# Turning the second layer's input with a transposing DMA instead of TensorE

## The edit

The 16 identity matmuls of a tile and the two copies go. SyncE issues one transposing DMA for each tile, from `xn1` to the tile's columns of `R1`, and what waited for the copies waits for its semaphores `h1_in`. Banks 6 and 7 are free, so the output projection rotates through eight banks instead of six. At the stage's end the four `glu(0, tg)` follow one another on each engine.

```diff
     for n in range(16):
         for dg in range(4):
-            f.add(("o0", n, dg), turn(0, 6))
-            if n >= 2 and dg == 1:
-                f.add(("t1", n - 2, 0), 6)
-                f.add(("t1", n - 2, 1), 7)
+            f.add(("o0", n, dg), turn(0, 8))
...
-    for n, tgs in ((14, (3, 2)), (15, (1, 0))):
-        f.add(("t1", n, 0), 6)
-        f.add(("t1", n, 1), 7)
-        for tg in tgs:
-            glu(0, tg)
+    for tg in (3, 2, 1, 0):
+        glu(0, tg)
...
# TensorE
-            def turn_next(n):
-                T.wait_ge(xn1_done, n + 1)
-                turn_tile(("t1", n), xn1[n % 2])
             def glu(c, tg):
                 if c == 0:
-                    wait_turned(("t1", 4 * (3 - tg) + 3))
+                    for j in range(2):
+                        T.wait_ge(h1_in[j], 32 * (4 - tg))
...
-                    if n >= 2 and dg == 1:
-                        turn_next(n - 2)
...
# ScalarE (VectorE alike, with its own half)
-            def turn_next(n):
-                i = 15 - n
-                b, f, d = FL["t1", n, 0]
-                A.wait_ge(full[b], f)
-                A.activation(out=R1[:, 0:8, i * 128:(i + 1) * 128],
-                             in_=banks[b].bitcast(BF16).rearrange("p (a b) -> p a b", a=8),
-                             func=AF.Copy).then_inc(drained[b], 1)
...
                 if n >= 2:
-                    b, f, d = FL["t1", n - 2, 1]
-                    A.wait_ge(full[b], f)
+                    A.wait_ge(h1_in[n % 2], 16 * (n // 2))
...
# SyncE
+            def turn0(n):
+                Q.wait_ge(xn1_done, n + 1)
+                Q.dma_start(out=R1[:, :, (15 - n) * 128:(16 - n) * 128], in_=xn1[n % 2][:],
+                            transpose=True).then_inc(h1_in[n % 2], 16)
             for n in range(16):
...
+                if n >= 1:
+                    turn0(n - 1)
                 store0(n)
+            turn0(15)
```

More of the change, by code:

```diff
@@ L390, in build @@
         sq_done, std_done, rcp_done, xn_done = sem("sq_done"), sem("std_done"), sem("rcp_done"), sem("xn_done")
+        h1_in = sems("h1_in", 2)
         sig_done = sem("sig_done")
@@ L1086, in vector_program @@
                 late = (gi, tg)
-            def turn_next(n):
-                evict_half(("t1", n), 1, R1, 15 - n)
             def glu(c, tg):
@@ L1107, in vector_program @@
                     pool_lin(*late)
-                if n >= 2:
-                    turn_next(n - 2)
                 V.wait_ge(osq_done, 4 * n + 4)
@@ L1151, in vector_program @@
             V.wait_ge(id32_in, 16)
-            for hf in range(2):
-                b, f, d = FL["t1", 15, hf]
-                V.wait_ge(full[b], f)
+            for j in range(2):
+                V.wait_ge(h1_in[j], 128)
             for gg in range(3):
@@ L1382, in gpsimd_program @@
             G.wait_ge(xn1_done, 16)
-            behind_fill(("t1", 14, 0))
+            G.wait_ge(h1_in[0], 128)
             for j in range(2):
```

## The computation

```python
# end of layer 0
o = y @ w_out                       # (S, 2048) @ (2048, 2048)
x = x + rms_norm(o, ln_post_even)   # float32
# start of layer 1
h = rms_norm(x, ln_pre_odd)
p = h @ w_in_odd                    # contracts over the channels of h
...
d = ga * jax.nn.sigmoid(gb)         # ga, gb: the first columns of p that the kernel computes
```

## The kernel as it stood

| what | value |
|---|---|
| time, median of 3 runs | 2212.87 us (2208.68 to 2615.28) |
| profiled execution, its time | 2209.29 us |
| its span, slowest core | 2208.1 us (cores 2199.0 to 2208.1) |
| TensorE (PE) busy | 2150.5 us, 97% of the span |
| VectorE (DVE) busy | 978.7 us, 44% |
| ScalarE (ACT) busy | 640.5 us, 29% |
| GpSimd (POOL) busy | 601.7 us, 27% |
| chain that ended last | PE 94%, DMA 3%, DVE 1% |
| line 631 (layer 0's output projection) in the chain | 10% |
| line 449 (identity matmuls) in the chain | 1% |

### Its profile

The page is one execution under the profiler, slowest core; times in us unless marked ns, Lnnn a source line. Parts: engine busy times, 40 slices in busy tenths (PEclk is TensorE's granted clock), DMA queues, the critical chain, the costliest instruction groups (busy, mean ns, idle before and its releaser), DMA issues.

```text
span 2208.1 us, 36061 instructions; the slowest of 8 cores (2199.0 to 2208.1 us)
## 1 busy us (share of the span) xinstructions
PE 2150.5 (97%) x12716; PEld 1115.1 (51%) x12716; DVE 978.7 (44%) x1174; ACT 640.5 (29%) x1250; POOL 601.7 (27%) x638
## 2 busy tenths in 40 slices
PE   5999999999988899999999999999999999999998
PEld 3544566666655444444445555544444444444443
DVE  5500277777766578444433223256422222222222
ACT  4511255555544311333431222244100000012221
POOL 0000166666655301133222333410000000003333
PEclk9999999999999999999999999999999999999999
DMA  9441166566665317633433132363422222473444
GB/s 269 122 65 26 21 95 88 90 92 94 93 96 98 67 34 113 170 129 141 153 125 77 42 74 46 70 119 87 86 38 39 38 38 38 78 130 123 152 152 164
DMA packets 168832, 208.26 MB, mean 94 GB/s; under 512 B 128849, under 2 KB 139601, under 8 KB 154705
## 3 DMA queue, kind: packets, MB, share of 16 engines
q1 hardware_dynamic: 147394, 134.13, 22.9%
q0 software_dynamic: 21264, 71.83, 20.0%
HBM read 198.04 MB, written 33.55 MB: 105 GB/s over the span
## 4 chain that ended last, share of the span: by engine, by line
PE 94%; DMA 3%; DVE 1%; issue 0%; ACT 0%; POOL 0%; SPq 0%; DVEq 0%; POOLq 0%; ACTq 0%
PE ps L437 59%; PE ps L710 10%; PE ps L631 10%; PE ps L516 5%; PE ps L656 3%; PE ps L561 3%; PE ps L530 2%; DMA ATt<-At 1%; PE ps L449 1%; DMA wg<-w0g 1%; DVE Cr L1003 1%; PE ps L588 1%; PE ps L539 0%; DMA xt<-x 0%; DMA xq<-x 0%
## 5 line engine op out<-in xcount | busy, mean ns | idle before, releaser
L437 PE MATMUL ps<-R,w1s 128*128 128x512 bf16 x2048 | 442.2, 379 | 0.0
L1312 POOL TENSOR_TENSOR At<-Cr 128x512 bf16<-128x512 f32 (+3 forms) x320 | 289.2, 912 | 292.3 <-DVE Cr L1003 259.2
L437 PE MATMUL ps<-R,wg 128*128 128x512 bf16 x1536 | 338.7, 381 | 0.0
L437 PEld LDWEIGHTS ps<-R,w1s 128*128 128x128 bf16 x2048 | 200.4, 98 | 241.6
L437 PE MATMUL ps<-R,wh 128*128 128x512 bf16 x1024 | 253.2, 381 | 0.3 <-issue 0.2
L437 PEld LDWEIGHTS ps<-R,wg 128*128 128x128 bf16 x1536 | 149.9, 98 | 177.9 <-issue 4.0
L437 PE MATMUL ps<-R,w1c 128*128 128x512 bf16 x1024 | 224.5, 379 | 1.9 <-DVE tmp L1122 1.9
L1003 DVE TENSOR_TENSOR_SCAN Cr<-ps,Cr,msk 128x512 f32<-128x512 f32 (+2 forms) x192 | 207.9, 1083 | 29.4 <-ACT ps L785 11.0
L785 ACT ACTIVATE ps<-ps 128x512 f32<-128x512 f32 (+3 forms) x320 | 165.9, 521 | 166.8 <-PE ps L530 166.0
L1003 DVE TENSOR_TENSOR_SCAN Cr<-ps,msk 128x512 f32<-128x512 f32 (+3 forms) x128 | 142.8, 1118 | 115.5 <-ACT ps L785 99.7
L631 PE MATMUL ps<-R,R 128*128 128x512 bf16 x768 | 170.8, 379 | 0.0
(11 more groups left out here) (133 smaller groups left out, 2062.9 us busy)
## 6 DMA issues: line engine op xcount, KB each, us to landing
xr<-x SPq DMA_DIRECT2D x16, 1024.0 KB, 6.8
x1s<-xr SPq DMA_DIRECT2D x16, 1024.0 KB, 4.7
w1s<-w1s POOLq DMA_DIRECT2D x8, 2048.0 KB, 14.6
xr<-x1s SPq DMA_DIRECT2D x16, 1024.0 KB, 6.7
out<-xr SPq DMA_DIRECT2D x15, 1024.0 KB, 4.7
wh<-w0h POOLq DMA_DIRECT2D x32, 384.0 KB, 5.5
xt<-x SPq DMA_DIRECT2D x8, 1024.0 KB, 15.0
xq<-x SPq DMA_DIRECT2D x8, 1024.0 KB, 16.7
```

The lines of the kernel that those rows point to most:

```text
L437: ins = T.matmul(banks[b], lhsT=w[:, dc, c0:c0 + 128], rhs=src[:, dc, tg * 512:(tg + 1) * 512], start=(dc == 0), stop=(dc == 15))
L1312: G.tensor_tensor(out=At[t % 5][:, 0:n], in0=C[:, 512 * c:512 * c + n], in1=C[:, 512 * c + 1:512 * c + 1 + n], op=SUB).then_inc(sub_done, 1)
```

## Expected

The prediction took TensorE's unbroken row of matmuls to bound the kernel where the change acts. From 2212.9 us it took 16.1 us (13.4 of identity matmuls, 2.7 of bank wait), the DMA hidden: 2196 us, range 2187 to 2214.

## On the chip

The edit saved 0.67% of the run time.

The kernel takes 2196.5 us (median of 7 runs, 2195.09 to 2204.96), the kernel before 2211.82 us beside it (median of all its 7 runs, lowest 2208.68). The ratio is 0.9933, with a 95% interval of 0.9924 to 0.9943: 0.67% faster, some 15 us.

A forecast was written before the change was run, and what follows sets the result against it.

The forecast's parts named there:

- TensorE bounds the stage: From 896 to 1130 us the chain of waits is unbroken matmuls: 13.81 us projection, then 0.89 us identity matmuls a tile.
- The copies that go give nothing by themselves: ScalarE, VectorE and GpSimd have idle time in every tile, so dropping the copies alone gains nothing.
- 13.4 us of identity matmuls and 2.7 us of bank wait, 16.1 us: Leaving TensorE's path: 0.89 us at 15 of 16 tiles, plus the gap before layer 1's first product; 16.1 us together.
- The eight banks give 2.7 us: Between projection's end and next layer's first product, the needed banks belong to the tile before, so the 2.7 us go.
- A whole tile's DMA issues in 4.7 us and lands in 6 to 7: Estimated from a quarter-size transposing DMA (1.2 us issue, 2.6 us landing); hidden mid-stage by 13.8 us a tile and slack.
- At the end no wait, or one of a microsecond: After projection's end the last DMA lands at 19 to 20 us; the product needing it comes at 20.7 us.
- Nothing later takes the gain back: After this stage nothing is near enough to its limit to take back the gain.
- The opposite way: Every DMA takes 16.3 us, the last product waits 8.6 us: about 2245 us; slower by over 2% had chance 0.07.

## Afterwards

### Why the prediction was right

The main cause of the gain is that TensorE's unbroken row got shorter: 16 identity matmuls a tile, 0.89 us, stood on the path at 15 of 16 tiles, 13.4 us. With these matmuls and the six banks put back, the DMA left to do the turning, the matmuls' results unread and no copy made, the kernel took 2211.99 us, ratio 0.9996 (0.9985 to 1.0007) to the kernel before: all of the gain was gone. With the six banks alone put back it took 2201.37 us, so the greater part is the matmuls.

- "TensorE bounds the stage": right. Before, the chain of waits of the whole stage was TensorE's but for one gap; after, 992 projection matmuls stand in a row of 214.11 us.
- "The copies that go give nothing by themselves": right. They were 16.4 us of ScalarE and 10.9 us of VectorE, and the run without them but with the identity matmuls and the six banks gains nothing.
- "13.4 us of identity matmuls and 2.7 us of bank wait, 16.1 us": right. From the first projection matmul to the first convolution it is 279.4 to 279.6 us before and 263.1 to 263.6 us after, 15.8 to 16.5 us less. The whole kernel's 0.67% (0.57 to 0.76%) is 12.6 to 16.8 us of 2212 us, so it agrees; the profiled executions alone differ by 13.7 us in span, since the slowest core began the stage 2.3 us later in the one after. That the forecast of 2196 met the median of 2196.5 to half a microsecond is luck: the interval is 4 us wide.
- "The eight banks give 2.7 us": right for the size of the wait, but its price can be higher. With six banks put back alone the stretch grew to 266.0 to 266.1 us on six cores, by 2.4 to 3 us; on two, one of them the slowest, the granted clock fell behind the empty gap, and 267.8 and 268.3 us came out. That kernel took 2201.37 us, where 2212.9 - 13.4 = 2199.5 us were due. With only the banks of the products rotated in the kernel before, so that the first finds its banks free, the stretch fell by some 2 us, about the 1.9 us that TensorE had been idle. The kernel before did not have the clock's cost: there 0.89 us of identity matmuls lay in the gap, 1.9 us of idle time were left, and the clock stayed at 1.00 on all eight cores.
- "A whole tile's DMA issues in 4.7 us and lands in 6 to 7": mis-sized in the middle of the stage, near at the end. The issue took 2.8 us and the landing 4.6 us (medians), for four times the data of the one that took 1.2 and 2.6 us, so the time to landing does not grow in proportion: 4.6 - 2.6 = 2.0 us for three more quarters of 131 KB, 197 GB/s. The last DMA issued in 5.5 us and landed in 7.6 us, beside a load of weights and the last store, both issued some 5 us before it; whether they slowed it, no run shows.
- "At the end no wait, or one of a microsecond": right, with two sizes that were off. The last product waited 0.14 us on the slowest core, and on another core the chain went through the DMA. By the median's 4.6 us the DMA would have landed 3 us early; the estimate was too long for the middle tiles and came near for the last, which took 3 us more than the median; that is partly luck. With the 16 DMAs left out the stretch is 263.1 to 263.2 us everywhere, so they cost at most 0.5 us.
- "Nothing later takes the gain back": right. From the first convolution to the end the slowest core has 2208.1 - 1175.5 = 1032.6 us before and 2194.4 - 1161.7 = 1032.7 us after.
- The opposite way, a DMA that takes 16.3 us at each tile, for about 2245 us: it did not come; the slowest of the 16 took 7.8 us on the core that had the longest.

The Trainium skill's page "VectorE: DVE Perf Modes", section "The three transpose paths", gives 390 ns for a 128x128 bf16 block on TensorE and 1309 ns for the DMA, and its "Rules for kernel authors" take TensorE where the result may stand in PSUM and the DMA otherwise. Here the result is wanted outside PSUM, and the runs agree with the rule. The figures are another matter, and for blocks in a row the measurement decides: 16 of them cost TensorE 0.89 us, 56 ns each, and the DMA 4.6 us, 0.29 us each. By the blocks' own time TensorE is the faster here too, but it was the engine that set the end, so it counted 0.89 us a tile on the path and the DMA almost nothing.

The Trainium skill's page "DMA: Bandwidth & Descriptors", section "Latency and other measured facts", gives 261 GB/s for a transposing DMA whose middle dimension is not contiguous. By that a tile of 524 KB takes 2.0 us of transfer, an estimate from the page; the 197 GB/s worked out above from two landing times are below it, with other transfers in flight; no run here shows the transfer by itself.

### What to carry to other kernels

Work that an engine at its limit does for others (turning tiles, here 0.89 us of every 14.7) was worth its own length on the path when it went to a DMA queue that had room, and what the other engines saved beside it was worth nothing. Look at the DMA's last instance first: it has no next tile to hide behind, and here it fitted only because three products of 6.9 us could run before the one that needs it. When banks come free, look at which ones the next stage takes first, since here a rotation that ended on them cost 2.7 us at the change of stage.

### What the runs showed of the hardware

- A gap in TensorE's row can cost more than its length. In one execution TensorE had empty gaps of 2.7 to 3.3 us at the same place; behind them the granted clock fell on two of eight cores (0.71 in the first 4 us on one) and stayed at 1.00 on the other six, and the fall cost 1.7 us on top of the gap. With 0.89 us of identity matmuls in that gap, and 1.9 us of it idle, none of the eight cores fell.
- One transposing DMA of 128x2048 bf16 issued in 2.8 us (median) and landed after 4.6 us, while four of 128x512 would take 4 x 1.17 = 4.7 us to issue. The last one, beside a weight load and a store, took 5.5 us to issue and 7.6 us to land.
- The DMA engines' busy share rose by 0.23 over 55 us (0.40 to 0.63) for four such tiles; at 13.81 against 14.71 us a tile that is 0.63 x 13.81 - 0.40 x 14.71 = 2.8 us of all 16 engines for a tile, and the loads and stores beside it landed 0.2 us later.
